# Two transformer blocks on one core: halo columns held still, a junction reordered, splits and down operands issued earlier

**Profiler page.** The page is one execution under the profiler, slowest core; times in us unless marked ns, Lnnn a source line. Parts: engine busy times, 40 slices in busy tenths (PEclk is TensorE's granted clock), DMA queues, the critical chain, the costliest instruction groups (busy, mean ns, idle before and its releaser), DMA issues.

```text
span 2096.9 us, 31180 instructions
## 1 busy us (share of the span) xinstructions
PE 2007.2 (96%) x11938; PEld 1725.9 (82%) x11938; DVE 1056.8 (50%) x1616; ACT 737.2 (35%) x1158; POOL 62.2 (3%) x112
## 2 busy tenths in 40 slices
PE   6999978999899999999999999999999989999998
PEld 6777757788787888878899989989889879989886
DVE  4666665666425355552535554545655245444433
ACT  4333322323124232322335544555542123232322
POOL 2000000000002000000100000000000010000000
PEclk9999988999999999999999999999999889999999
DMA  5322212232133233233232222222222213333231
GB/s 155 81 60 70 60 31 71 71 75 76 60 116 95 81 99 91 81 103 98 71 101 71 72 72 71 71 72 71 62 61 71 81 41 101 100 89 92 82 112 57
DMA packets 244005, 167.32 MB, mean 80 GB/s; under 512 B 5293, under 2 KB 231701, under 8 KB 243910
## 3 DMA queue, kind: packets, MB, share of 16 engines
q1 hardware_dynamic: 242224, 160.98, 26.9%
q10 hardware_dynamic: 1286, 4.23, 0.6%
q0 software_dynamic: 400, 0.72, 0.1%
HBM read 163.81 MB, written 2.10 MB: 79 GB/s over the span
## 4 chain that ended last, share of the span: by engine, by line
PE 77%; issue 18%; DVE 3%; ACT 2%; POOL 0%; ACTq 0%; POOLq 0%; DVEq 0%
PE pj L1577 9%; PE pj L1579 8%; PE pj L1578 8%; PE pj L1150 5%; PE pj L1151 5%; PE pj L1149 5%; PE pj L1206 2%; PE zz L1150 2%; PE zz L1149 2%; PE pj L1207 2%; PE zz L1151 2%; PE pj L1208 2%; PE oa L1206 2%; PE zz L1206 2%; PE oa L1208 2%
## 5 line engine op out<-in xcount | busy, mean ns | idle before, releaser
L1847 DVE TENSOR_TENSOR w_lo<-raw,w_hi 128x1024 fp32r<-128x1024 f32 x299 | 365.4, 1222 | 329.4 <-ACT w_hi L617 324.5
L617 ACT ACTIVATE w_hi<-raw 128x1024 fp32r<-128x1024 f32 x299 | 314.6, 1053 | 231.4 <-PE tr L1208 158.5
L1577 PE MATMUL pj<-x_hi,w_hi 128*128 128x258 f32 (+1 forms) x1280 | 369.2, 288 | 4.9 <-issue 4.9
L1578 PE MATMUL pj<-x_lo,w_hi 128*128 128x258 f32 (+1 forms) x1280 | 362.8, 283 | 0.0
L1579 PE MATMUL pj<-x_hi,w_lo 128*128 128x258 f32 (+1 forms) x1280 | 362.7, 283 | 0.0
L1149 PE MATMUL pj<-x_hi,w_hi 128*128 128x512 f32 x760 | 307.9, 405 | 5.3 <-ACT m_cvin L786 3.7
L1150 PE MATMUL pj<-x_lo,w_hi 128*128 128x512 f32 x760 | 302.4, 398 | 0.0
L1151 PE MATMUL pj<-x_hi,w_lo 128*128 128x512 f32 x760 | 300.5, 395 | 0.0
L1577 PEld LDWEIGHTS pj<-x_hi,w_hi 128*128 128x128 f32 x1280 | 242.7, 190 | 9.3 <-issue 5.3
L1578 PEld LDWEIGHTS pj<-x_lo,w_hi 128*128 128x128 f32 x1280 | 243.1, 190 | 0.8
L1579 PEld LDWEIGHTS pj<-x_hi,w_lo 128*128 128x128 f32 x1280 | 243.3, 190 | 0.0
(11 more groups left out here) (555 smaller groups left out, 3590.0 us busy)
## 6 DMA issues: line engine op xcount, KB each, us to landing
raw<-in_l_w_in_dram SPq DMA_DIRECT2D x113, 512.0 KB, 4.0
raw<-in_w_in_dram SPq DMA_DIRECT2D x64, 512.0 KB, 4.0
raw<-in_w_up_gate_dram SPq DMA_DIRECT2D x44, 512.0 KB, 3.9
raw<-in_l_w_out_dram SPq DMA_DIRECT2D x32, 512.0 KB, 3.6
raw<-in_w_down_dram SPq DMA_DIRECT2D x22, 512.0 KB, 3.6
raw<-in_w_proj_conv_dram SPq DMA_DIRECT2D x8, 512.0 KB, 4.0
raw<-in_w_proj_attn_dram SPq DMA_DIRECT2D x8, 512.0 KB, 4.1
raw<-in_w_out_dram SPq DMA_DIRECT2D x8, 512.0 KB, 3.5
```

What stands on the lines that cost most here:

```text
L617: act.activation(w_hi[:, slot], raw[:, slot], ACT.Copy).then_inc(hi_done, 1)
L1577: pe.matmul(dst, w_hi[:, slot, k, :], hi[:, k, tok], start=(k == 0), stop=False)
L1578: pe.matmul(dst, w_hi[:, slot, k, :], lo[:, k, tok], start=False, stop=False)
L1847: dve.tensor_tensor(w_lo[:, slot], raw[:, slot], w_hi[:, slot].bitcast(F32), ALU.subtract).then_inc(lo_done, 1)
```

**Timings so far.**

- runs, us: 2095.51, 2097.96, 2099.27 (median 2097.96)
- profiled execution, us: 2098.64
- its span, us: 2096.9
- TensorE busy: 2007.2 us (96%)
- VectorE, ScalarE busy: 50%, 35%
- mean granted TensorE clock: 0.975 of full speed

**Computes.**

```python
y = jnp.concatenate([y_a, y_b], axis=-1)
return jnp.einsum('bse,ed->bsd', y, w_out)          # output product O: 2048 -> 1024
...
return jnp.einsum('bse,ed->bsd', y, w_out)          # layer 1, output product R: 2048 -> 1024
...
merged = gate_conv * branch_conv + gate_attn * branch_attn
return merged @ w_out                               # second block, mixer output W: 1024 -> 1024
...
h = h + rms_norm(mix, g_post_mix[layer])            # the junction behind W
ffn = conv_gated_mlp(rms_norm(h, g_pre_ffn[layer]), w_up_gate[layer],
                     conv_w_ffn[layer], w_down[layer])
```

**Patch.** Five edits:

- **Halo.** `halo` now holds the 8 (or 4) columns of `mcat` still and moves 512 columns of `w_hi` (or `w_lo`): 16 products a halo instead of 64, into partitions 0 to 7 of two banks. VectorE copies the first result into `hl_t` (8 x 1024) and adds the second. `halo_turn`, at point (2, 0), turns it back with 8 small products against `sel8`, which also adds the hi and the lo rows. From there the halo goes on as before.
- **Order behind W.** TensorE: `w_turn(0)` from (2, 2) to (2, 1), first `halo_sum` from (2, 0) to (2, 2), `w_turn(1)` from (3, 2) to (3, 1). ScalarE: `square_row(3, 1)` ahead of `round_row(3, 0)`. VectorE: below.
- **Fourth split.** In O, R and W it moves out of `project`: on ScalarE ahead of the y blocks (O) and the gains' DMA issues (O, R, W), on VectorE ahead of the diagonals (O); in R and W VectorE's order stays.
- **Spread.** `ml_spread` of the last head moves from (0, 2) to (0, 3).
- **Down operands.** The first four `round_f` and `rest_f` move ahead of the last two `up`; the last gains' DMA issue moves behind the split of the fourth down tile.

```diff
@@ TensorE @@
-                    during=at_point({(0, 2): [lambda: ml_spread(HM - 1)]}),
+                    during=at_point({(0, 3): [lambda: ml_spread(HM - 1)]}),
...
-                    for m in range(KD):
-                        at = m * 2 * MA
-                        pe.matmul(dst[:, at:at + 2 * MA], w_hi[:, slot, m, :], mcat[:, k, :],
-                                  start=(j == 0 and m == 0), stop=False, skip_group_check=True)
-                        ins = pe.matmul(dst[:, at:at + MA], w_lo[:, slot, m, :], mcat[:, k, 0:MA],
-                                        start=False, stop=(j == NSLOT - 1), skip_group_check=True)
+                    for nh in range(2):
+                        w = slice(nh * (KD // 2), (nh + 1) * (KD // 2))
+                        pe.matmul(pair[0:2 * MA, nh, :], mcat[:, k, :], w_hi[:, slot, w, :], start=(j == 0), stop=False,
+                                  skip_group_check=True)
+                        ins = pe.matmul(pair[0:MA, nh, :], mcat[:, k, 0:MA], w_lo[:, slot, w, :], start=False,
+                                        stop=(j == NSLOT - 1), skip_group_check=True)
...
+            def halo_turn():
+                pe.wait_ge(N["gained"], 2 * NT + 2)
+                pe.wait_ge(HL["step"], HALO_STEP["added"])
+                for k in range(KD):
+                    ins = pe.matmul(oa[:, 0, 2 * KD * MA + k * MA:2 * KD * MA + (k + 1) * MA],
+                                    hl_t[:, k * P:(k + 1) * P], sel8[:], start=True, stop=True, skip_group_check=True)
+                ins.then_inc(HL["step"], 1)
...
-                    after=at_point({(1, 3): [halo_whole], (2, 0): [lambda: halo_sum(0)], (2, 2): [lambda: w_turn(0)],
-                                    (3, 0): [lambda: halo_sum(1)], (3, 2): [lambda: w_turn(1)]}))
+                    after=at_point({(1, 3): [halo_whole], (2, 0): [halo_turn], (2, 1): [lambda: w_turn(0)],
+                                    (2, 2): [lambda: halo_sum(0)], (3, 0): [lambda: halo_sum(1)],
+                                    (3, 1): [lambda: w_turn(1)]}))
@@ ScalarE @@
+            split(O_0 + AHEAD)
             ml_tail(HM - 1)
...
-                split(tile0 + AHEAD)
...
+            split(R_0 + AHEAD)
             load_gains(2, l1_post_g, g_pre_mix_2[0])
...
-            act.wait_ge(tile_done, W_0 + NSLOT)
+            split(W_0 + AHEAD)
             load_gains(3, g_post_mix_2[0], g_pre_ffn_2[0])
...
-            load_gains(4, g_post_ffn_2[0])
...
             for k in range(4):
                 round_f(k, k)
+            up(KF - 2, KF // 2 - 1, 0)
+            up(KF - 1, KF // 2 - 1, 2)
             split(N_0 + AHEAD)
+            load_gains(4, g_post_ffn_2[0])
@@ VectorE @@
+            split(O_0 + AHEAD)
             ml_diagonals(HM - 1)
...
             halo_whole()
+            scale_row(3, 1)
+            halo_turned()
             rest_row(3, 0)
-            scale_row(3, 1)
+            gain_row(3, 2)
             halo_mean(0)
-            gain_row(3, 2)
             halo_residual()
             split(F_0)
+            add_row(3, 2)
             halo_mean(1)
             rest_row(3, 1)
             halo_split()
-            add_row(3, 2)
```

More of the change, by code:

```diff
@@ L418, in two_models @@
         HALO_STEP = {name: i + 1 for i, name in enumerate(
-            "part kept whole square1 sum1 mean1 power1 square2 sum2 mean2 power2 split".split())}
+            "part kept whole added turned square1 sum1 mean1 power1 square2 sum2 mean2 power2 split".split())}
         FF = sems("ffn", "half u conv gelu y yhi ylo")
@@ L1107, in _ @@
             first_ups()
-            with act.Fori(1, KF // 2) as i:
+            with act.Fori(1, KF // 2 - 1) as i:
                 up(i * 2, i, 0)
                 up(i * 2 + 1, i, 2)
-            load_gains(4, g_post_ffn_2[0])
             def round_f(k, c):
@@ L1753, in _, with halo @@
                        ready=None if f else last_item)
-            def halo(n, dst, step):
+            def halo(n, pair):
                 for j in range(NSLOT):
@@ L1758, in halo @@
                     k = n + j - W_0
-                    for m in range(KD):
-                        at = m * 2 * MA
-                        pe.matmul(dst[:, at:at + 2 * MA], w_hi[:, slot, m, :], mcat[:, k, :],
-                                  start=(j == 0 and m == 0), stop=False, skip_group_check=True)
-                        ins = pe.matmul(dst[:, at:at + MA], w_lo[:, slot, m, :], mcat[:, k, 0:MA],
-                                        start=False, stop=(j == NSLOT - 1), skip_group_check=True)
+                    for nh in range(2):
[4 more added lines that the diff above has]
+                                        stop=(j == NSLOT - 1), skip_group_check=True)
                 ins.then_inc(HL["step"], 1)
             def halo_part():
-                halo(W_0, tr[:, 1, :], "part")
+                halo(W_0, tr)
             def halo_whole():
                 pe.wait_ge(N["gained"], 2 * NT + 1)
-                halo(W_0 + NSLOT, zz[:, 1, :], "whole")
+                halo(W_0 + NSLOT, zz)
+            def halo_turn():
[5 more added lines that the diff above has]
+                ins.then_inc(HL["step"], 1)
             def halo_sum(n):
-                if n == 0:
-                    pe.wait_ge(N["gained"], 2 * NT + 2)
                 pe.wait_ge(HL["step"], HALO_STEP[f"square{n + 1}"])
@@ L1915, in _ @@
             dve.wait_ge(S["copied"], 1)
+            dve.tensor_tensor(sel8[:], ident[0:2 * MA, 0:MA], ident[0:2 * MA, MA:2 * MA], ALU.add)
             rda, ada = col["dag"]
@@ L2486, in halo_part, with halo_turned @@
                 dve.wait_ge(HL["step"], HALO_STEP["part"])
-                hi, lo = halo_columns(tr[:, 1, :])
-                link(dve.tensor_copy(hl_p[:], hi))
-                dve.tensor_tensor(hl_p[:], hl_p[:], lo, ALU.add).then_inc(HL["step"], 1)
+                dve.tensor_copy(hl_t[:], tr[0:2 * MA].rearrange("p b n -> p (b n)")).then_inc(HL["step"], 1)
             def halo_whole():
                 dve.wait_ge(HL["step"], HALO_STEP["whole"])
-                hi, lo = halo_columns(zz[:, 1, :])
-                link(dve.tensor_tensor(hl_p[:], hl_p[:], hi, ALU.add))
-                link(dve.tensor_tensor(hl_y[:], hl_p[:], lo, ALU.add))
+                dve.tensor_tensor(hl_t[:], hl_t[:], zz[0:2 * MA].rearrange("p b n -> p (b n)"),
+                                  ALU.add).then_inc(HL["step"], 1)
+            def halo_turned():
+                dve.wait_ge(HL["step"], HALO_STEP["turned"])
+                link(dve.tensor_copy(hl_y[:], oa[:, 0, 2 * KD * MA:3 * KD * MA].rearrange("p (k t) -> p k t", t=MA)))
                 dve.tensor_tensor(hl_g[:], hl_y[:], post2, ALU.mult)
@@ L2585, in _ @@
             first_ups()
-            with dve.Fori(0, KF // 2 - 1) as i:
+            with dve.Fori(0, KF // 2 - 2) as i:
                 link.loop(i, 2 * (KW2 - 1))
```

11 lines of the change are left out of this document (4 added, 7 removed).

**After the run.** The kernel now needs 1.6% less time.

The changed kernel takes 2062.74 us (median of 4 runs, 2062.07 to 2064.51), the kernel before 2098.4 (4 runs): a ratio of 0.9839, 95% interval 0.9826 to 0.9852. The forecast was 2067, in a range of 2061 to 2076. The profiled execution took 2064.51 us, its span fell from 2096.9 to 2062.8, by 34.1.

A forecast was written before the change was run, and what follows sets the result against it. The prediction took TensorE's own stream and its gaps to bound the kernel. Its terms, 10.3 + 0.3 + 1.4 + 6.9 + 2.9 + 7.9 - 0.3 + 1.6, gave 31.0 us off 2098.64, so 2067, range 2061 to 2076.

The forecast's parts named there:

- O, 10.3: First output product: moving the fourth split ahead removes a 7.8 us gap and 2.5 us of low clock behind it.
- rival 2: The first output product finds another wait where the split was, losing its 10.3 us: 2078; chance 0.06.
- W, 1.4: Third output product: rounding the fourth tile ahead of two DMA issues removes 1.4 of TensorE's 1.56 us wait.
- Halo products, 6.9: First halo: 32 wide products at 0.2305 us, 3.7 us per halo, save 6.9 us at the first.
- Clock behind the first halo, 2.9: The 24 products behind the first halo run at full clock, 5.53 us instead of 8.47: 2.9 us saved.
- Rival 1: Narrow halo products let the clock fall: 6.4 us lost, 2074, at worst 2081; chance 0.24.
- Second halo to the first up products, 7.9: Second halo's start to first up product: 24.1 us instead of 32.6, less clock lost behind a pause: 7.9 us saved.
- that costs 1.6 us, of which 1.0 lies in the 1.1 us wait: Behind the second halo sum: clock dropped by the 3.6 us pause costs 1.6 us, 1.0 of it within a 1.1 us wait.
- First up products, -0.3, and down, 1.6: First up products lose 0.3 us to a just-in-time weight tile; the down product's wait goes, saving 1.6 us.
- the other waits in them keep their places: First up products: waits other than the third weight tile's keep their places in the order; only 0.3 us taken off.
- Rival 3: Narrow products cheaper than full ones, or the second sum waits less: 2060, or 2064 at half; chance 0.06.
- Rival 4: Slower: narrow products and pauses keep the clock down to the first up products' end, 53 us more, 2120; chance 0.02.

The follow-up runs named there:

- x9: The kernel before, unedited, run for a second trace: 2096.86 us, one run.
- x10: The kernel before, unedited, run for a third trace: 2091.58 us, one run.
- x8: The changed kernel with the new halo products cut in four, 64 a halo of 128 moving columns: 2067.82 us, one run.
- x1: The kernel before with only the three fourth splits, the later spread and the down operands, old halo and junction kept: 2079.44 us, ratio 0.992.
- x5: The changed kernel run again, unedited, as base for later runs: 2063.35 us, ratio 0.9853 to the kernel before.
- x4: The changed kernel with VectorE's halo mean and residual ahead of group 2's gain row, second mean right behind it: 2059.54 us, ratio 0.9829 to the kernel before.
- x2: The kernel before with only the new halo products, the turn back and the new junction order: 2082.19 us, ratio 0.9929.
- x3: As x2, but with the junction's old order on TensorE, VectorE and ScalarE: 2081.2 us, ratio 0.9932.
- x6: The changed kernel with the old junction order, that of x3, splits and down operands kept: 2065.93 us.

**Why the prediction was right, and where its terms were off.**

**What bounds it.** TensorE's stream and gaps: right. The chain's shares are the same after.

**O, 10.3.** 10.5 measured, in every kernel with the moved split (377.24 or 377.25 from O's first product to R's). The wait and the low clock behind it both went, and nothing took their place: rival 2 falls. **R, 0.3**: 0.4. **W, 1.4**: 1.6 against the first trace, but x9 and x10 show that W's wait was between 0.4 and 1.6 in the kernel before; the term was a reading of one execution.

**Halo products, 6.9.** A narrow product steps by 0.23 us, the value of a full one: 3.70 a halo. x8 shows why: with so few columns held the step goes with the moving columns (0.060 for 128, 0.23 for 512). The Trainium skill, "TensorE: Matmul & The Clock Gate", section on the back-to-back issue gap, says that a product's turn is set by its load and its columns together. The traces agree: 0.111 with 128 held and 8 moved, 0.060 with 8 held and 128 moved. The 131 ns of the same section were seen in no trace here: products of 512 columns over 128 rows step by 0.22 us or more in all of them.

**Clock behind the first halo, 2.9.** The choice the forecast was least sure of: 1.00 in the new halos and in the 24 products behind the first, in all eight traces that have them. Rival 1 falls. In x1, which has the old halo without W's wait in front of it, the clock fell too (0.78 in the first halo, 0.79 in the 24 products behind it, which took 6.95 us), so it was not that wait that took it. Against x9 and x10 the two halo terms are 8.2 together instead of 9.8, since the old halo lost less of its clock there (0.69 and 0.74 in it, where the first trace has 0.65).

**Second halo to the first up products, 7.9.** 7.0 measured. The walk held to some 0.3 us as far as the second sum: halo 3.7, the turn waits 0.24 (0.4 forecast), sum at 17.6 (17.4), its wait 3.32 (3.6). The step that was mis-sized is "that costs 1.6 us, of which 1.0 lies in the 1.1 us wait". Behind the sum 18 products and 8 transposes took 7.53 us (stretch at 0.66); at full clock they need 18 x 0.2305 + 0.79 = 4.94. So the clock cost 2.6, and the wait before the turn was not there: the mean came at 1672.65, the slowed products let TensorE reach the turn only at 1673.61. 2.6 in place of 1.1 + 0.6 is the missing 0.9.

**First up products, -0.3, and down, 1.6.** Together 3.1 instead of 1.3. The down product's wait of 1.6 went as forecast. The -0.3 was mis-sized by 1.7, as the step "the other waits in them keep their places" left the clock out: the 2.0 us wait for row group 3 did keep its place, but the clock that fell behind it before stayed at 1.00 after. The stretch behind it before:

```profile
1725.44:1729.94 4.50, 4.50 (x25) 4.50 (x25) 0.00 (x0) 0.00 (x0) 0.00 (x0) 0.62 0.00 0
```

No step of the forecast saw this coming, and what decides it stays open (last section): these 1.7 us are luck.

**The sum.** 31.0 forecast, 32.5 at the places. The profiled execution that the sum was made against was a long one: later runs of the kernel before have medians of 2096.7 and 2096.46, and 2091 occurs. What unchanged code gave (1.6 net) is less than it gives from one execution of a kernel to the next (x9 and x10, x5). The sum is nearer than its terms: 0.9 too much at the second halo and 1.8 too little behind it partly cancel. The measured 2062.74 lies just below the forecast's own 2063 to 2070. Rival 3's band (2060 to 2064) holds it, but not for its reasons: products and wait were as walked. Rival 4 falls with rival 1: in the changed kernel no low clock reaches into the first up products.

**What to carry over.**

When few columns meet many, hold the few and move the many: 64 products behind loads of 128 columns took 9.0 to 10.7 us here, 16 with 8 or 4 columns held 3.70 for the same work, with 1.8 once for the turn back. And a full busy row says little: the old halo's was full, 10.63 of 10.63 us, with the clock at 0.65. When a wait is left, look for the short instruction that it hangs on and what stands ahead of it in the same queue: a mean of 0.18 us behind a gain row that itself waited 2.26 us, and the second mean behind a weight tile and an add, cost 5.6 us at their place (x4). Last, compare stages from start to start before comparing totals: code that nobody had touched hid a gain of 3 us (x2, x3) and added 3 to another (x1).

**What was not expected.**

**Unchanged code differs by 3 us from execution to execution.** R's last product to W's first takes about 598 or about 601.5 us, whatever the kernel. Between x10 and the first trace the 3.5 us lie in pieces: at two places, some 230 and 350 us in, TensorE pauses 0.6 and 0.3 us longer in the first trace; behind the first of them it loses 1.5 us and behind the second 1.1, and in the 15 us around each the clock is 0.89 there and 1.00 in x10. The pause does not decide it by its length. At the second place x9 paused for the shorter time and lost its clock, x10 for the longer and kept it; the product behind the pause and the 15 us around it, in x9 and then in x10:

```profile
1378.70 0.58 PE L1577 MATMUL pj<-x_hi,w_hi 128*128 128x258 f32 x1 [1.89 <-issue]
1372.60:1387.60 15.00, 13.11 (x104) 12.32 (x102) 7.32 (x8) 7.49 (x11) 0.00 (x0) 0.89 0.25 73
...
1375.25 0.38 PE L1577 MATMUL pj<-x_hi,w_hi 128*128 128x258 f32 x1 [2.07 <-issue]
1371.16:1386.16 15.00, 12.93 (x112) 12.14 (x111) 8.82 (x11) 8.10 (x14) 0.00 (x0) 1.00 0.26 73
```

So x9 agrees with the first trace in its sum alone: its second pause is 0.5 us shorter, and the code behind it 0.4 longer. The Trainium skill, "TensorE: Matmul & The Clock Gate", Part 1, says that the gate watches activity in a rhythm of its own, which a kernel's start does not reset; by that the same pause costs the clock in one execution and not in the next. The rows of x9 and x10 agree.

**The same wait, with and without its clock.** The 2.0 us wait for row group 3 was followed by low clock in all three traces of the kernel before and in x1 to x4 and x6, and not in the changed kernel, x5 and x8, which share one junction. It goes with the kernel more than with the execution, so the chance of the paragraph above alone does not explain it. What came earlier in the junction may set it: in these three the clock had fallen behind the second sum and come back 16.4 to 16.5 us before that wait began; in the others it had been back for 17.8 us or more, in x6 for 18.3 behind the same fall. No run moved that time alone, and it stays open.
